# Inputs of a hybrid decoder layer laid out for long transfers, and two thirds of its modulation tiles moved amid the indexer scores

## What was changed

Inputs are laid out before the launch: x transposed, one array `vecs` of 128 rows with all small vectors in their final places, and w_ada, w_in, w_out, w_up, w_down as tiles in which a partition's part is one row of 8 KB. So each tile is one transfer from rows to rows, and the transposes of the start, the row loads and the store of x to `scr_x` are gone; the first residual reads x from the input. The loads of the start are, in order, `vecs`, the masks of `cst`, tiles 0 and 1 of w_ada, x in four parts; the rotary tables follow after pair 0.

Tiles 0 and 1 of w_ada are multiplied ahead of the sum of squares, 2 to 7 behind it; these eight are shift and scale of norm 1. The other 16 are loaded behind pair 4 and multiplied in the indexer scores: behind step n = 0, 3, 6, ... a unit (`late_unit`), behind step n = 2, 5, 8, ... its turn (`turned`), with the copy on ScalarE behind relu n = 0, 3, 6, .... Their results go through `px[:, 1]`. Pairs 5 and 6 are loaded when the last units have freed the slots. The addition of their bias is one VectorE instruction behind the last score.

`norm_apply` has a new form: the 8 sample columns of all k in three VectorE instructions; then for each k one instruction for the scaled tile, ScalarE adds the shift as it rounds, and a second VectorE instruction makes the low part. GpSimd has no part in it.

The diff, cut to its core:

```diff
+        N_FIRST, P_FIRST = 8, 5
...
         def load_pair(sp, n):
+            sp.dma_start(raw[:, n % 2], w_in[n]).then_inc(s_raw[n % 2], 16)
+
+
+        raw_at = [16 * (N_FIRST // 2)] * 2
+        PAIR_AT, ADA_AT = [], []
+        for n in range(len(PAIRS)):
+            if n == P_FIRST:
+                for v in range(N_ADA - N_FIRST):
+                    raw_at[(v + 1) % 2] += 16
+                    ADA_AT.append(raw_at[(v + 1) % 2])
+            raw_at[n % 2] += 16
             PAIR_AT.append(raw_at[n % 2])
...
+        def norm_squares(act, src, sq):
 
             for k in range(KT):
-                if 8 * n + k >= 2:
-                    act.wait_ge(s_ss, 8 * n + k - 1)
+                act.wait_ge(s_xk[k // 2], 16)
+                if k >= 2:
+                    act.wait_ge(s_ss, k - 1)
...
+        def norm_apply(dve, link, src, rst, dst, h8, hi, lo):
+
+            link(dve.scalar_tensor_tensor(aff[:], modT[:, 8:16], 1.0, par[:, 48:56].unsqueeze(2).broadcast_to([P, KT, 9]),
+                                          ALU.add, ALU.mult))
+
+            def scaled(k):
+
+                if k >= 2:
+                    dve.wait_ge(s_hl, k)
+                dve.scalar_tensor_tensor(dst[:, k % 2, 0:T], src[:, k, 0:T], aff[:, k, 8:9], rst[:, 0:T], ALU.mult, ALU.mult
+                                         ).then_inc(s_h, 1)
+
+            def low(k):
+
+                dve.wait_ge(s_hh, k + 2)
+                dve.scalar_tensor_tensor(lo[:, k, 0:T], dst[:, k % 2, 0:T], modT[:, k, 8:9], hi[:, k, 0:T].bitcast(F32),
+                                         ALU.add, ALU.subtract).then_inc(s_hl, 1)
+
+            link(dve.tensor_tensor(h8, src[:, :, T:TT], rst[:, T:TT].unsqueeze(1).broadcast_to([P, KT, NB]), ALU.mult))
+            link(dve.tensor_tensor(h8, h8, aff[:, :, 0:8], ALU.mult))
+            dve.tensor_tensor(h8, h8, modT[:, 0:8, 0:8], ALU.add).then_inc(s_h, 1)
+            scaled(0)
+            dve.wait_ge(s_hh, 1)
+            dve.tensor_tensor(lo[:, :, T:TT], h8, hi[:, :, T:TT].bitcast(F32), ALU.subtract).then_inc(s_hl, 1)
             for k in range(KT):
+                if k + 1 < KT:
+                    scaled(k + 1)
+                low(k)
+
+        def norm_hi(act, dst, h8, hi):
+
+            act.wait_ge(s_h, 1)
+            act.activation(hi[:, :, T:TT], h8, ACT.Copy).then_inc(s_hh, 1)
             for k in range(KT):
+                act.wait_ge(s_h, k + 2)
+                act.activation(hi[:, k, 0:T], dst[:, k % 2, 0:T], ACT.Identity, bias=modT[:, k, 8:9]).then_inc(s_hh, 1)
...
+            def ada(u):
+
+                sp.dma_start(raw[:, u % 2], w_ada[u]).then_inc(s_raw[u % 2], 16)
+
+            sp.dma_start(vec[:], vecs).then_inc(s_par, 16)
+            sp.dma_start(cst[:, 0:K_COS], consts[:, 0:K_COS]).then_inc(s_cst, 16)
+            ada(0)
+            ada(1)
+            for h in range(4):
+                sp.dma_start(xT[:, 2 * h:2 * h + 2], xT_in.rearrange("k p t -> p k t")[:, 2 * h:2 * h + 2]).then_inc(s_xk[h], 16)
+            for u in range(2, N_FIRST):
+                sp.wait_ge(s_ada, u - 1)
+                ada(u)
             for n in range(len(PAIRS)):
                 if n < 2:
-                    sp.wait_ge(s_ada, N_ADA - 1 + n)
+                    sp.wait_ge(s_ada, N_FIRST - 1 + n)
+                elif n >= P_FIRST and n < P_FIRST + 2:
+                    sp.wait_ge(s_ada, N_ADA - 1 + n - P_FIRST)
                 else:
                     sp.wait_ge(s_split, 2 * n - 2)
                 load_pair(sp, n)
+                if n == 0:
+                    sp.dma_start(cst[:, K_COS:], consts[:, K_COS:]).then_inc(s_cst, 16)
+                    sp.dma_start(pgt[:], page_table.rearrange("b n -> (b n)").unsqueeze(0)).then_inc(s_pt, 16)
+                if n == P_FIRST - 1:
+                    for v in range(N_ADA - N_FIRST):
+                        if v < 2:
+                            sp.wait_ge(s_split, 2 * P_FIRST - 2 + 2 * v)
+                        else:
+                            sp.wait_ge(s_ada, N_FIRST + v - 1)
+                        sp.dma_start(raw[:, (v + 1) % 2], w_ada[N_FIRST + v]).then_inc(s_raw[(v + 1) % 2], 16)
...
+            def unit(u):
+
+                s = u % 2
+                pe.wait_ge(s_raw[s], 16 * (u // 2 + 1))
+                v = raw[:, s].rearrange("p (k n) -> p k n", k=KT)
                 for k in range(KT):
+                    ins = pe.matmul(pj[0:9, 0, s, 0:256], cT[:, k], v[:, k], start=(k == 0), stop=(k == KT - 1))
+                ins.then_inc(s_ada, 1)
+
+            def late_unit(v):
+
+                s = (v + 1) % 2
+                pe.wait_ge(s_raw[s], ADA_AT[v])
+                pe.wait_ge(s_arow, N_FIRST + v - 1)
+                w = raw[:, s].rearrange("p (k n) -> p k n", k=KT)
+                for k in range(KT):
+                    ins = pe.matmul(px[0:9, 1, v % 2 * 256:v % 2 * 256 + 256], cT[:, k], w[:, k], start=(k == 0), stop=(k == KT - 1))
+                ins.then_inc(s_ada, 1)
+
+            def turned(u):
+
+                s = u % 2
+                pe.wait_ge(s_arow, u + 1)
+                for b in range(2):
+                    ins = pe.matmul(px[:, 0, u * 18 + b * 9:u * 18 + b * 9 + 9],
+                                    mod_rows[:, s * 256 + b * P:s * 256 + b * P + P], ident[0:9, 0:9], start=True, stop=True)
+                ins.then_inc(s_ptr, 1)
+
+            for i in range(N_FIRST // 2):
+                for u in (2 * i, 2 * i + 1):
+                    unit(u)
+                for u in (2 * i, 2 * i + 1):
+                    turned(u)
+                if i == 0:
+                    norm_sums(pe, E, 0)
             pe.wait_ge(s_rt, 1)
...
                 ins.then_inc(s_is, 1)
+                if n % 3 == 0:
+                    late_unit(n // 3)
+                if n % 3 == 2:
+                    turned(N_FIRST + n // 3)
...
+            act.wait_ge(s_par, 16)
+            act.activation(cT, cT, ACT.Silu).then_inc(s_csil, 1)
+
+            def mod_row(u, src):
+
+                act.wait_ge(s_ada, u + 1)
+                act.activation(mod_rows[:, u % 2 * 256:u % 2 * 256 + 256], src, ACT.Copy).then_inc(s_arow, 1)
+
+            for u in range(2):
+                mod_row(u, pj[0:9, 0, u % 2, 0:256])
             act.wait_ge(s_eps, 1)
+            norm_squares(act, xT, E)
             norm_root(act, ROT[:], 0)
+            for u in range(2, N_FIRST):
+                mod_row(u, pj[0:9, 0, u % 2, 0:256])
+            norm_hi(act, O, h8a, act_hi)
...
+                if n % 3 == 0:
+                    mod_row(N_FIRST + n // 3, px[0:9, 1, n // 3 % 2 * 256:n // 3 % 2 * 256 + 256])
...
+            def mods(m0, m1):
+
+                dve.wait_ge(s_ptr, m1 // 2)
+                link(dve.tensor_tensor(modT[:, m0:m1], px[:, 0, 9 * m0:9 * m1].rearrange("p (m c) -> p m c", c=9),
+                                       par[:, m0:m1].unsqueeze(2).broadcast_to([P, m1 - m0, 9]), ALU.add))
+
+            dve.wait_ge(s_par, 16)
             dve.wait_ge(s_rt, 1)
             link(dve.reciprocal(ROT[:], ROT[:]))
+            mods(0, 2 * N_FIRST)
+            norm_apply(dve, link, xT, ROT[:], O, h8a, act_hi, act_lo)
+            dve.wait_ge(s_hl, KT + 1)
+            dve.wait_ge(s_cst, 32)
...
+            mods(2 * N_FIRST, 48)
...
-                for j in range(2):
-                    for u in range(2):
-                        sp.dma_start(wo_view[s][64 * u:64 * u + 64, 4 * j:4 * j + 4], w_out2[j, u][:, :, n * 256:n * 256 + 256]
-                                     ).then_inc(s_raw[s], 16)
+                sp.dma_start(raw[:, s], w_out[n]).then_inc(s_raw[s], 16)
...
-            sp.dma_start(x2T[:, 0:2], d_x3[:, 0:2]).then_inc(s_crow, 16)
-            sp.dma_start(x2T[:, 2:KT], d_x3[:, 2:KT]).then_inc(s_cst, 16)
+            sp.dma_start(x2T[:, 0:2], x_in3[:, 0:2]).then_inc(s_crow, 16)
+            sp.dma_start(x2T[:, 2:KT], x_in3[:, 2:KT]).then_inc(s_cst, 16)
...
-                sp.dma_start(wo_view[SU], w_up2[:, :, bass.ds(e * 256, 256)]).then_inc(s_raw[SU], 16)
+                sp.dma_start(raw[:, SU], w_up[bass.ds(e, 1)].rearrange("e p x -> p (e x)")).then_inc(s_raw[SU], 16)
-                sp.dma_start(raw[:, SV].rearrange("p (k n) -> p k n", k=2), w_dn3[bass.ds(e, 1)].rearrange("e p k n -> p (e k) n")
-                             ).then_inc(s_raw[SV], 16)
+                sp.dma_start(raw[:, SV], w_down[bass.ds(e, 1)].rearrange("e p x -> p (e x)")).then_inc(s_raw[SV], 16)
...
+def column_tiles(w, n):
+
+    return w.reshape(KT, P, n, 256).transpose(2, 1, 0, 3).reshape(n, P, KT * 256)
...
+def layout(i):
+
+    import numpy as np
+    x = np.concatenate([i["x_prompt"][0], i["x_sample"][:, 0]])
+    w = i["w_in"][0].reshape(KT, P, WIN)
+    pairs = np.zeros((len(PAIRS), P, KT, 256), np.float32)
+    for n in range(len(PAIRS)):
+        for at, c, width in pair_columns(n):
+            pairs[n, :, :, at:at + width] = w[:, :, c:c + width].transpose(1, 0, 2)
```

(63 more changed lines are left out.)

214 lines of the change are left out of this document (26 added, 188 removed).

## The computation

```python
mod = jax.nn.silu(c) @ w_ada + b_ada                        # w_ada: 1024 x 6144
sh1, sc1, gt1, sh2, sc2, gt2 = [m[:, None, :] for m in jnp.split(mod, 6, axis=-1)]
h = rmsnorm(x, norm1_w) * (1.0 + sc1) + sh1
q, k, v, iq, ik, iw, z, xbc, dt, g_att, g_ssm = _split(h @ w_in, IN_WIDTHS)
isc = jax.nn.relu(jnp.einsum('bthd,bsd->bths', iq, ik).astype(jnp.float32) * IDX_DIM ** -0.5)
isc = jnp.einsum('bths,bth->bts', isc, iw.astype(jnp.float32))
...
x = x + gt1 * (merged @ w_out)
h2 = rmsnorm(x, norm2_w) * (1.0 + sc2) + sh2
x = x + gt2 * (jnp.square(jax.nn.relu(h2 @ w_up)) @ w_down)
```

## Baseline

| | |
|---|---|
| median of 3 runs | 2731.73 us (2719.04 to 2733.44) |
| profiled execution | 2729.15 us, span 2727.3 us |
| TensorE matmul busy | 2340.0 us, 86% of the span |
| VectorE busy | 1523.3 us, 56% |
| GpSimd busy | 952.5 us, 35% |
| ScalarE busy | 559.5 us, 21% |
| mean granted TensorE clock | 0.912 of 2.4 GHz |
| read from and written to HBM | 160.4 MB and 45.4 MB |

### One profiled run, no edit

The page is one execution under the profiler, slowest core; times in us unless marked ns, Lnnn a source line. Parts: engine busy times, 40 slices in busy tenths (PEclk is TensorE's granted clock), DMA queues, the critical chain, the costliest instruction groups (busy, mean ns, idle before and its releaser), DMA issues.

```text
span 2727.3 us, 35167 instructions
## 1 busy us (share of the span) xinstructions
PE 2340.0 (86%) x13428; PEld 2088.2 (77%) x13428; DVE 1523.3 (56%) x2322; ACT 559.5 (21%) x909; POOL 952.5 (35%) x800
## 2 busy tenths in 40 slices
PE   6979789999999947765788887737999999999995
PEld 4449648999999946664677744327999999999995
DVE  0046255799999967775666617473643333323237
ACT  3011141110013332224444412111211000000003
POOL 0024102333333234325888710054143333333335
PEclk8989859999999978887999967758999999999997
DMA  5741201322222132323211013354211111011122
GB/s 193 228 154 34 69 0 54 93 93 93 93 93 93 62 88 62 93 54 70 47 33 33 22 51 110 89 146 132 78 47 32 62 31 62 31 62 31 62 77 78
DMA packets 230538, 206.71 MB, mean 76 GB/s; under 512 B 24307, under 2 KB 214899, under 8 KB 230300
## 3 DMA queue, kind: packets, MB, share of 16 engines
q1 hardware_dynamic: 199994, 160.32, 20.9%
q10 hardware_dynamic: 30454, 45.31, 4.6%
HBM read 160.36 MB, written 45.36 MB: 75 GB/s over the span
## 4 chain that ended last, share of the span: by engine, by line
PE 37%; DVE 8%; POOL 6%; issue 2%; DMA 1%; ACT 1%; ACTq 1%; SPq 0%; DVEq 0%; POOLq 0%
PE pj L1827 28%; PE px L1257 3%; POOL Pr L1189 3%; DVE sP L844 2%; DVE m8b L843 1%; POOL q_hl L1180 1%; PE pj L1460 1%; DVE Pr L1349 1%; PE pj L1246 1%; PE pj L1479 1%; DVE S L1667 1%; DMA raw<-in_w_out 1%; POOL q_hl L1177 0%; PE pj L1234 0%; PE pj L1233 0%
## 5 line engine op out<-in xcount | busy, mean ns | idle before, releaser
L235 PE MATMUL pj<-act_hi,whi 128*128 128x344 f32 x1344 | 431.1, 321 | 3.7 <-POOL wlo L218 2.3
L235 PE MATMUL pj<-act_hi,wlo 128*128 128x344 f32 x1344 | 430.4, 320 | 0.0
L235 PE MATMUL pj<-act_lo,whi 128*128 128x344 f32 x1344 | 430.1, 320 | 0.0
L210 POOL CAST whi<-raw 128x512 fp32r<-128x512 f32 (+2 forms) x100 | 67.1, 696 | 685.6 <-PE pj L235 512.4
L1827 PE MATMUL pj<-ahi,whi 128*128 128x344 f32 x816 | 263.8, 323 | 5.8 <-DVE M L1684 4.7
L1827 PE MATMUL pj<-ahi,wlo 128*128 128x344 f32 x816 | 262.0, 321 | 0.0
L1827 PE MATMUL pj<-alo,whi 128*128 128x344 f32 x816 | 261.6, 321 | 0.0
L235 PEld LDWEIGHTS pj<-act_hi,whi 128*128 128x128 f32 x1344 | 253.6, 189 | 4.8 <-issue 4.8
L235 PEld LDWEIGHTS pj<-act_hi,wlo 128*128 128x128 f32 x1344 | 253.5, 189 | 0.0
L235 PEld LDWEIGHTS pj<-act_lo,whi 128*128 128x128 f32 x1344 | 253.0, 188 | 0.0
L1189 POOL TENSOR_SCALAR Pr<-Pr,ri 128x128 f32<-128x128 f32 (+7 forms) x128 | 222.1, 1743 | 63.5 <-DVE ri L1319 59.9
(11 more groups left out here) (385 smaller groups left out, 4659.1 us busy)
## 6 DMA issues: line engine op xcount, KB each, us to landing
raw<-in_w_ada SPq DMA_DIRECT2D x24, 1024.0 KB, 5.2
raw<-in_w_in SPq DMA_DIRECT2D x40, 512.0 KB, 5.2
raw<-in_w_up SPq DMA_DIRECT2D x16, 1024.0 KB, 5.9
raw<-in_w_down SPq DMA_DIRECT2D x16, 1024.0 KB, 4.9
scr_g<-O ACTq DMA_DIRECT2D x16, 516.0 KB, 2.6
scr_c<-E ACTq DMA_DIRECT2D x16, 516.0 KB, 2.7
raw<-in_w_in SPq DMA_DIRECT2D x8, 1024.0 KB, 5.3
xb<-scr_c SPq DMA_DIRECT2D x8, 1024.0 KB, 6.3
```

Source lines behind the costliest of these rows:

```text
L210: ins = pool.tensor_copy(whi[:, hs, 0:kt, c0:c1], a)
L235: ins = pe.matmul(pj[:, hs, n, 0:W3], w[:, hs, k], a[:, k, c], start=(k == 0 and m == 0), stop=(k == kt - 1 and m == 2))
```

## A guess before measuring

TensorE's modulation work was taken to bind the start, not bytes. Start -127, scores +38 and w_out -4.5 sum to -93.5 us: 2635.7 for a profiled execution, 2637 for the median, range 2612 to 2677.

## Timing with the edit

New time over old: 0.9673, so faster.

The changed kernel takes 2638.41 us (median of 4 runs, 2637.45 to 2639.66) against 2732.59 (4 runs, 2719.04 to 2737.42): ratio 0.9673, 95% interval 0.965 to 0.9696. Forecast were 2637 and 2612 to 2677. Its profiled execution took 2638.78 us for a span of 2637.0, and that of before 2729.15 for 2727.3.

What follows compares the result with a forecast made beforehand.

Steps and rivals of the forecast that it cites:

- Start to block 2: From the span's start to block 2 of the projection: block 2 starts at 92.2 instead of 219.32, 127 us earlier, bounds 115 and 130.
- Unit 2: Start: third modulation unit, behind the sums of squares, begins at 30.5 us; 29 at the fast end, 39.5 at the slow.
- The step from the end of unit 6 to the first product: Start, ahead of the projection: 13.5 us in the profile, kept less 0.3 for longer packets, 13.2; first product at 65.5.
- the vector side: VectorE's work behind unit 7's turn: two additions, the eight-column part and one scaled tile, about 6 us, ready before the split.
- the slow bound: Start to block 2: only 115 us earlier, with x slow and the first two vector instructions held up by the split, 3 us.
- the first products: Projection's first eight k: TensorE binds, 24.2 us with 1.5 us of the lower clock, where the profile had 32.1.
- The scores: Indexer score stretch with sixteen modulation units put in: 38 us longer, fast end 28, slow end 60.
- the charge for the lower clock at the beginning: Score stretch: 3 us added, taking it from +35 to +38, because the clock is 1.2 GHz when it begins.
- The question on which 20% of the chance hung: Rival: clock stays at 1.2 GHz for part of the scores; 2684 us for half of it, range 2660 to 2710, chance 0.20.
- Pair 5: Input pair loaded behind the moved tiles: first block split at about 452, just ahead of 454.6; otherwise up to 3 us wait.
- w_out: Output weights: 2 MB at 415 GB/s take about 5 us less out of a 5.5 us wait, -4.5 us, bounds 0 and -5.5.
- the one sign that did not come true: Expected sign in the trace: a wait of under 2 us at the third w_out pair.

## Review

### Why the prediction was right, and where it was off

*Start to block 2, -127 forecast, -123.4 measured.* Unit 2 began at 32.20, not 30.5: units 0 and 1 took 9.30 us for 7.1, their first 4 to 5 us at the lower clock's pace (instructions 0.43 us apart, though the granted clock reads 1.00 there), which the prediction counted for the scores but not here. That unit 0 could begin at 7.41 was luck: in the five other traces with the same loads it began at 9.3 to 9.6, and with the same norm 1 behind them the first product stood at 70.3 to 70.7. The rounds were shorter (8.5 for 9.13), since tiles land in 4.8 us for 5.2 and TensorE hardly waits: -1.3. The step from the end of unit 6 to the first product is the mis-sized one: 15.7 us, not 13.2. The split was ready after 11.7 us, earlier than thought; the vector side, "about 6 us", took 11.05 from its first addition to the first product. I had put a price for just this, 3 us for the split beside it, into the slow bound and not into the value; the runs without the overlap show 5.2 us. TensorE was busy for 25.1 us in the first products, 24.2 were forecast. At the prediction's own rate the second tile and x would be there at 8.8 and 19.0 us, not at 9.3 and 19.5; nothing else hangs on that.

*The scores, +38 forecast, +34.9 measured.* Groups of three took 6.42, 6.97, 7.50, 8.02 and 8.55 us for widths of 512 to 1024, forecast 6.5, 7.2, 7.6, 8.05, 8.5. The 3 us are the charge for the lower clock at the beginning: it fell on the first late unit (4.75 us), ahead of the first sum, where TensorE had time. Within a group two small misses cancel: the score ahead of a unit took 1.9 us at 1024 columns and not 1.71, and from the pair behind the unit to the next score it was 3.1 us and not 3.2. The question on which 20% of the chance hung, whether the clock stays up with the units, is settled by the runs: with sixteen full units in all or nine in the stretch 1.00, with two or none 0.64 and 0.61.

The Trainium skill's rule (TensorE: Matmul & The Clock Gate, What's actually happening), that sustained activity releases the low state, fits the first late unit, with which the upper level came (granted 0.50 from 211 to 213 us, 0.94 from 213 to 216); being counted busy alone did not bring it, at 97% and 0.50 in the run with column groups.

*Pair 5* was hidden, as forecast: GpSimd had its first block split at 327.2, ahead of 329.84. Its split slowed VectorE's last sums (1.61 for 1.28 us).

*w_out, -4.5 forecast, -1.4 measured.* The wait of 5.5 us fell to 2.6 and not under 2, the one sign that did not come true, and 1.4 us came back as waits for later tiles (4.5 for 3.1). The size is not firm: the changed kernel's 868.0 us to the end are among the longest of the eleven traces with this layout, whose shortest is 864.0, and 864.9 would have met the forecast. The run with the old tiles puts the layout at 3.0 us, with the same doubt.

*The sum* is 3.2 us off: +3.6 at the start, -3.1 in the scores and -1.0 ahead of them, +3.1 at w_out, +0.6 between. Start and scores cancel, so that the total is so near is luck; the mechanisms, with the split's hold on VectorE priced too low, are those forecast.

### What to carry over

Moving work from a stretch bound by an engine into one where that engine runs at its lower clock can cost less than the work: here 59.8 us of work cost 33. Ask what the stretch would run at if it were filled. A start that is short of one engine is shortened by taking work off it: sums on VectorE, column groups, buffers and the other order of norm 1 together brought the first product 22 us forward, where the weights' layouts gave 3 to 5 in all. And what is moved takes its transfer along, into the stores and splits of its new place.

### What the runs showed of the hardware

- VectorE with two inputs in SBUF and GpSimd take turns by whole instructions: 0.22 us became 2.38, 1.27 became 3.38, and GpSimd's 1.04 became 2.03.
- Scores of half the rows, TensorE counted 94% busy, ran at 1.2 GHz for 51.6 us in the kernel before, and with short units among them, counted 97% busy, for 38.2; with a full unit in every third or fifth score the granted clock was 2.4 GHz throughout, and the widest scores ran at it without units.
- f32 products of 32 output rows in four column groups: sixteen instructions in 1.07 us for 3.62, both at the upper level.
- Of two 1 MB tiles issued 0.45 us apart the first was there at 7.4 to 10.3 us (8.9 without x behind it), the second 2.3 to 2.4 us later in the four traces that show it.
- ScalarE waited 5.87 and 3.44 us for a small store of its own where 1 MB tiles were loading beside it; without such loads it was at most 1.9.
